# Latent attention: head 0's projections between the value tiles, the prompt's values behind the second scores, output-weight remainders one tile later

### Which function is being tuned?

```python
q_lat, kv_lat, k_rope = split(h @ w_in)                 # 384, 256 and 64 columns
q = rms_norm(q_lat) @ w_q_b                             # per head 128 plain and 64 rotary columns
k_nope, v = split(rms_norm(kv_lat) @ w_kv_b)            # per head 128 and 128 columns
s = q_nope @ k_nope.T + q_rope @ k_rope.T
p = softmax(s / sqrt(192))
y = concat_heads(p @ v) @ w_out
```

### What does the change do?

The keys and queries of head 0 get banks of their own (2 and 3 for the keys, 0 and 1 for the queries) and are projected behind the value tiles 1 and 2, with ScalarE's copies placed in the same order. The sixth value tile (the prompt's) moves behind the second scores of head 0 and into banks 2 and 3; head 1's keys wait for its copies. The waits ahead of the scores are set to match. On VectorE the subtractions that make the remainders of the output weights (`split_out`) are called one query tile later within the heads; ScalarE's rounding of these weights stays where it was.

```diff
@@ -279,6 +279,7 @@
         GATE_BANK = (6, 7, 6, 7)
         DIAG = PR.rearrange("p a n -> p (a n)")[:, KVL:KVL + 2 * HALF].rearrange("p (j n) -> p j n", j=2)
         QL_BANK = (4, 4, 6, 4, 4)
+        PROJECTED_BANK = ((2, 0), (2, 2))
         KV_ORDER, KV_BANK = (1, 2, 3, 0, 4, 5), (5, 5, 7, 7, 5, 5)
         take = carve(WLAST, 2 * SLOT)
         LATN = take(NT, WIN)
@@ -1142,13 +1143,12 @@
                         keys_turned(5)
                     if t >= 2:
                         rotary_hi(t - 2)
-                for kt in range(NK):
+                def values(kt):
+
                     for half in range(2):
                         act.wait_ge(MA["vv_mm"], 2 * kt + half + 1)
                         dst = B1[:, kt, half * HALF:(half + 1) * HALF] if kt < NT else VP[:, half * HALF:(half + 1) * HALF]
-                        act_copy(dst, ps[:, 6 + half, :]).then_inc(MA["vv_ev"], 1)
-                    if kt < 2:
-                        rotary_hi(NT - 2 + kt)
+                        act_copy(dst, ps[:, (6 if kt < NT else 2) + half, :]).then_inc(MA["vv_ev"], 1)
 
                 def exps(h, t):
                     n = NT * h + t
@@ -1164,8 +1164,8 @@
                 def projected(h, n):
 
                     act.wait_ge(MA["kn_mm"], 2 * h + n + 1)
-                    dst = (KN_HI, QN_HI)[n][:, h % 2, :]
-                    act_copy(dst, ps[:, 2:4, :].rearrange("p a n -> p (a n)")[:, 0:(NK * P, TOK)[n]]).then_inc(MA["kn_hi"], 1)
+                    dst, bank = (KN_HI, QN_HI)[n][:, h % 2, :], PROJECTED_BANK[h > 0][n]
+                    act_copy(dst, ps[:, bank:bank + 2, :].rearrange("p a n -> p (a n)")[:, 0:(NK * P, TOK)[n]]).then_inc(MA["kn_hi"], 1)
 
                 def split_out(h, t):
                     if (h, t) in WO_SPLITS:
@@ -1178,8 +1178,13 @@
                 def heads_hi(t, lo, hi):
                     act_copy(OT_HI[t][:, lo * P:hi * P].rearrange("p (h t) -> p h t", t=P), OT[:, lo:hi, t * P:(t + 1) * P]).then_inc(MA["ot_hi"], 1)
 
-                projected(0, 0)
-                projected(0, 1)
+                for kt in range(NT):
+                    values(kt)
+                    if kt < 2:
+                        rotary_hi(NT - 2 + kt)
+                    if kt in (1, 2):
+                        projected(0, kt - 1)
+
                 def weights_across(h, t):
 
                     act.wait_ge(MA["pt_tr"], NT * h + t + 1)
@@ -1195,6 +1200,8 @@
                     for t in range(NT):
                         if t < 3:
                             exps(h, t + 1)
+                        if t == 0 and h == 0:
+                            values(NT)
                         if t in (1, 2) and h + 1 < MH:
                             projected(h + 1, t - 1)
                         weights_across(h, t)
@@ -1801,8 +1808,8 @@
 
                 def projected_lo(h, n):
                     dve.wait_ge(MA["kn_hi"], 2 * h + n + 1)
-                    to = slice(0, (NK * P, TOK)[n])
-                    rest((KN_LO, QN_LO)[n][:, h % 2, :], ps[:, 2:4, :].rearrange("p a n -> p (a n)")[:, to], (KN_HI, QN_HI)[n][:, h % 2, :]).then_inc(MA["kn_ev"], 1)
+                    to, bank = slice(0, (NK * P, TOK)[n]), PROJECTED_BANK[h > 0][n]
+                    rest((KN_LO, QN_LO)[n][:, h % 2, :], ps[:, bank:bank + 2, :].rearrange("p a n -> p (a n)")[:, to], (KN_HI, QN_HI)[n][:, h % 2, :]).then_inc(MA["kn_ev"], 1)
 
                 def split_out(h, t):
                     if (h, t) in WO_SPLITS:
@@ -1854,7 +1861,7 @@
                             scores_max(h + 1, 0)
                         if t == 0 and h:
                             head_out(h - 1, 0)
-                        split_out(h, t)
+                        split_out(*((h, t - 1) if t else (h - 1, NT - 1)))
                         if h == MH - 1 and t == 0:
                             heads_lo(1, 0, 0, 4)
                 split_out(MH, 0)
@@ -2466,18 +2473,14 @@
 
                 pe.wait_ge(w_in[4], base[4] + 32)
                 pe.wait_ge(gate_ev, 12)
-                for kt in range(NK):
+                def values(kt):
+
                     for half in range(2):
-                        if kt >= 1:
+                        if 1 <= kt < NT:
                             pe.wait_ge(MA["vv_ev"], 2 * kt + half - 1)
                         for c in range(2):
-                            last = mm(ps[:, 6 + half, :], KVT[:, c, kt * P:(kt + 1) * P], WV_[:, c, 4 * half:4 * half + 4, :], c == 0, c == 1)
+                            last = mm(ps[:, (6 if kt < NT else 2) + half, :], KVT[:, c, kt * P:(kt + 1) * P], WV_[:, c, 4 * half:4 * half + 4, :], c == 0, c == 1)
                         last.then_inc(MA["vv_mm"], 1)
-                    if kt < 2:
-                        rotary_tr(NT - 2 + kt)
-                pe.wait_ge(MA["qrt_ev"], NT)
-                pe.wait_ge(MA["vv_ev"], 2 * NK)
-                pe.wait_ge(MA["lat_rstd"], 2)
 
                 def scores(h, t):
 
@@ -2501,6 +2504,8 @@
                     if h == 0:
                         pe.wait_ge(w_in[0], base[0] + 48)
                     for n, (lo, hi) in enumerate(((0, HALF), (HALF, NK * P))):
+                        if h == 1:
+                            pe.wait_ge(MA["vv_ev"], 2 * NT + n + 1)
                         if h >= 2:
                             pe.wait_ge(MA["o_ev"], 2 * (h - 2) + n + 1)
                         for c in range(2):
@@ -2508,10 +2513,11 @@
                     last.then_inc(MA["kn_mm"], 1)
 
                 def project_queries(h):
-                    pe.wait_ge(MA["kn_ev"], 2 * h + 1)
+                    if h:
+                        pe.wait_ge(MA["kn_ev"], 2 * h + 1)
                     for n, (lo, hi) in enumerate(((0, HALF), (HALF, TOK))):
                         for c in range(3):
-                            last = mm(ps[:, 2 + n, 0:hi - lo], WQB[h // 4][:, c, h % 4, 0:P], QLT[:, c, lo:hi], c == 0, c == 2)
+                            last = mm(ps[:, PROJECTED_BANK[h > 0][1] + n, 0:hi - lo], WQB[h // 4][:, c, h % 4, 0:P], QLT[:, c, lo:hi], c == 0, c == 2)
                     last.then_inc(MA["kn_mm"], 1)
 
                 def head_out(h, part):
@@ -2537,8 +2543,18 @@
                         last = tr(ps[:, kt // 4, (kt % 4) * P:(kt % 4 + 1) * P], PR[:, n % 2, kt * P:(kt + 1) * P])
                     last.then_inc(MA["pt_tr"], 1)
 
+                values(0)
+                rotary_tr(NT - 2)
+                values(1)
+                rotary_tr(NT - 1)
                 project_keys(0)
+                values(2)
                 project_queries(0)
+                values(3)
+                values(4)
+                pe.wait_ge(MA["qrt_ev"], NT)
+                pe.wait_ge(MA["lat_rstd"], 2)
+
                 def out_heads(t, ks):
 
                     for half in range(2):
@@ -2565,7 +2581,12 @@
                 pe.wait_ge(MA["kn_ev"], 2)
                 scores(0, 0)
                 for h in range(MH):
+                    if not h:
+                        pe.wait_ge(MA["vv_ev"], 2 * NT)
                     scores(h, 1)
+                    if not h:
+                        pe.wait_ge(MA["kn_ev"], 1)
+                        values(NT)
                     if h:
                         head_out(h - 1, 0)
                     weights_across(h, 0)
```

### What does the profiler show before the change?

One profiled execution on the slowest core, in us unless ns is written; L12 is line 12 of the kernel. 1 busy time (PEld: TensorE's weight loads), 2 busy tenths in 40 slices (PEclk: granted clock), 3 DMA queues, 4 the chain that ended last, 5 costly groups with the idle time before them and its releaser, 6 DMA issues.

```text
span 2270.1 us, 26654 instructions
## 1 busy us (share of the span) xinstructions
PE 2168.4 (96%) x9810; PEld 1496.1 (66%) x9810; DVE 1670.5 (74%) x1899; ACT 1238.7 (55%) x1317; POOL 203.7 (9%) x246
## 2 busy tenths in 40 slices
PE   5999999999998999999999899998989999999995
PEld 3867868768764666666666555777856666666663
DVE  4684775765768888888988654444478988888986
ACT  4312212213225788788787544444457788788773
POOL 1000000000022011111001020000121001110011
PEclk9999999999999999999999999999999999999998
DMA  8533444434526999999999600001079999999992
GB/s 284 167 121 112 139 130 140 149 102 149 158 66 242 355 400 400 397 385 381 392 379 377 243 19 22 3 35 39 3 287 359 405 400 388 391 384 380 384 384 119
DMA packets 176974, 548.71 MB, mean 242 GB/s; under 512 B 14214, under 2 KB 27067, under 8 KB 176891
## 3 DMA queue, kind: packets, MB, share of 16 engines
q1 hardware_dynamic: 169594, 525.83, 62.1%
q0 software_dynamic: 4992, 17.57, 3.0%
q10 hardware_dynamic: 2304, 4.20, 0.5%
HBM read 521.96 MB, written 25.59 MB: 241 GB/s over the span
## 4 chain that ended last, share of the span: by engine, by line
PE 90%; DVE 4%; ACT 3%; SPq 1%; issue 1%; DMA 1%; POOL 1%; POOLq 0%; ACTq 0%; DVEq 0%
PE ps L1892 86%; PE ps L1895 4%; DMA RING_RAW<-in_ret_w_in_dram 1%; DMA B<-xn_rows,ROWI 0%; SPq L454 0%; ACT W_HI L349 0%; DVE B L1363 0%; POOL SMALL L643 0%; DVE X L1364 0%; ACT W L349 0%; DVE B L1338 0%; POOL SMALL L642 0%; ACT QN_HI L349 0%; SPq L452 0%; DVE B L1670 0%
## 5 line engine op out<-in xcount | busy, mean ns | idle before, releaser
L1625 DVE TENSOR_TENSOR W_LO<-RAW_W,W_HI 128x2048 fp32r<-128x2048 f32 x384 | 872.9, 2294 | 138.7 <-ACT W_HI L349 134.7
L349 ACT ACTIVATE W_HI<-RAW_W 128x2048 fp32r<-128x2048 f32 x384 | 731.2, 1918 | 181.9 <-PE ps L1892 155.8
L1892 PE MATMUL ps<-W_HI,XET_HI 128*80 128x512 f32 x1024 | 322.6, 397 | 6.5 <-DVE B L1666 5.8
L1892 PE MATMUL ps<-W_LO,XET_HI 128*80 128x512 f32 x1024 | 319.7, 393 | 0.0
L1892 PE MATMUL ps<-W_HI,XET_LO 128*80 128x512 f32 x1024 | 319.3, 393 | 0.0
L1892 PEld LDWEIGHTS ps<-W_HI,XET_HI 128*80 128x80 f32 x1024 | 151.1, 149 | 89.8 <-DVE B L1666 6.7
L1892 PEld LDWEIGHTS ps<-W_LO,XET_HI 128*80 128x80 f32 x1024 | 152.5, 149 | 85.6 <-issue 1.2
L1892 PEld LDWEIGHTS ps<-W_HI,XET_LO 128*80 128x80 f32 x1024 | 152.1, 149 | 84.3 <-issue 0.9
L1320 DVE SCALAR_TENSOR_TENSOR ADA_SUM<-ADA_RAW,NCOL,ADA_SUM 128x512 f32<-128x512 f32 x280 | 191.3, 746 | 0.6 <-DMA ADA_RAW<-in_ada_w_dram 0.4
L1892 PE MATMUL ps<-W_HI,HTE_HI 128*80 128x512 f32 x512 | 167.9, 404 | 8.6 <-issue 8.6
L1892 PE MATMUL ps<-W_LO,HTE_HI 128*80 128x512 f32 x512 | 163.4, 395 | 0.0
(11 more groups left out here) (283 smaller groups left out, 3203.1 us busy)
## 6 DMA issues: line engine op xcount, KB each, us to landing
RAW_W<-in_moe_w_gate_dram SPq DMA_DIRECT2D x128, 1024.0 KB, 6.8
RAW_W<-in_moe_w_up_dram SPq DMA_DIRECT2D x128, 1024.0 KB, 6.8
RAW_W<-in_moe_w_down_dram SPq DMA_DIRECT2D x128, 1024.0 KB, 7.6
ADA_RAW<-in_ada_w_dram SPq DMA_DIRECT2D x80, 512.0 KB, 3.7
RING_RAW<-in_ret_w_in_dram SPq DMA_DIRECT2D x48, 512.0 KB, 4.8
W<-in_ada_w_dram SPq DMA_DIRECT2D x4, 2048.0 KB, 14.3
RING_RAW<-in_ret_w_out_dram SPq DMA_DIRECT2D x16, 512.0 KB, 4.7
mix_rows<-B SPq DMA_DIRECT2D x10, 512.0 KB, 8.5
```

What stands on the lines that cost most here:

```text
L349: return nc.scalar.activation(out, in_, ACT.Copy, scale=scale)
L1625: V_.tensor_tensor(W_LO[:, slot], RAW_W[:, slot], W_HI[:, (place + i) % HSLOTS].bitcast(F32), ALU.subtract).then_inc(MS_["lo"], 1)
L1892: return T.matmul(out, lhsT, rhs, start=first, stop=last)
```

### How fast was the old version?

| | us |
|---|---|
| median of three runs | 2269.82 |
| the three runs | 2271.91, 2269.51, 2269.82 |
| profiled execution, span of core 0 | 2270.1 |
| TensorE busy in it | 2168.4 (96%) |
| VectorE busy in it | 1670.5 (74%) |
| ScalarE busy in it | 1238.7 (55%) |

### What was expected?

TensorE's matmuls set attention's pace, and the change acts on the gaps between them: 8 + 4.5 + 2 = 14.5 us, less 1 us, giving 2256 us, 8 times in 10 between 2250 and 2263.

### Did it help?

The kernel now needs 0.64% less time.

The changed kernel takes 2256.05 us (median of four runs, 2255.80 to 2256.90) beside 2270.86 us for the kernel before in the same comparison. The ratio is 0.9936, 95% interval 0.9922 to 0.9950: 0.64% faster. The forecast was 2256 us, in 2250 to 2263. The profiled execution has a span of 2254.1 us, before 2270.1 us. The one of the changed kernel is its run of 2255.90 us. That run was slower than the median, which is why the spans differ by 16.0 us and the medians by 14.8 us.

A forecast was written before the change was run, and what follows sets the result against it.

The forecast's parts named there:

- Head 0: Start of attention: TensorE's waits of 1.9, 1.7 and up to 2.7 us go, with most of 1.7 us of clock; about 8 us.
- The clock in head 0: Behind the waits at attention's start: granted clock averaging 0.86 over 12 us costs about 1.7 us, most of which goes.
- Heads 5 and 7: Output weights in attention: subtracting one query tile later ends VectorE's waits for ScalarE's rounding; counted 4.5 us and 2 us.
- a later subtraction: Head 7 of attention: the first output products now wait for output weights' remainders subtracted later; 1 us taken back.
- The shift to the end: Behind attention: the expert stage starts from attention's output, so the shift should reach the end; 14.5 us less 1 us.

### Why was the prediction right?

The kernel became faster because the change takes away three stalls of TensorE in attention: the waits at the start of head 0, one of 3.2 us in head 5, and those of head 7. By the traces attention is 19.05 us shorter: 9.54, 5.03 and 4.46 us in these three places, and nothing in the heads between (80.97 and 80.95 us for four of them). The time fell from 2270.86 to 2256.05 us, by 14.8 us; the forecast took 13.5 us from 2269.82 us and came to 2256 us.

- **Head 0: right mechanism.** The forecast put 6.3 us on three waits (for the keys' remainder, the queries' remainder and the first softmax) and 1.7 us on the slowed clock behind them. With the prompt's values put back ahead of the first scores, head 0 lost 2.91 us: that is the fill of the first softmax. With the old order of head 0 and only the weights' remainders moved, head 0 took 44.35 us; with the projections between the value tiles but the prompt's values first, 39.31 us, and the clock behind the waits was 1.00 in both. The projections' new place and banks are worth the difference, 5.04 us; place and banks were not tried apart. So the order is worth 2.91 + 5.04 = 7.95 us at full clock. The three waits that I counted were 6.3 us; I had left out a pause of 0.7 us ahead of the keys. The remaining 0.95 us stand in no row of waits.
- **The clock in head 0: not tied to these waits.** The kernel before lost 1.6 us to it, but with the same waits in place and only the remainders moved the granted clock stayed at 1.00. That term was counted as if the waits always brought it.
- **Heads 5 and 7: right mechanism, head 7 under-sized.** The forecast said that VectorE waited for ScalarE's rounding while the keys' remainder and the scaled weights stood behind it. With the remainders alone moved, the kernel took 2262.94 us and both heads have the lengths of the changed kernel (20.25 and 22.34 us); with the remainders alone put back into the changed kernel, it took 2264.84 us and the 3.2 us wait in head 5 is there again. Head 5 was put at 4.5 us and gave 5.03. Head 7 was put at 2 us less 1 us for a later subtraction; it gave 4.46 us, of which 25.75 - 22.35 = 3.4 us are left when the clock stays up. The forecast had gone by the longest wait for scaled weights there (2.5 us) where all of them came to 3.4 us, and the new wait is 0.5 us, not 1.
- **The parts add up, within the noise.** With only head 0 changed the ratio of the times is 0.9972, with only the remainders moved 0.9963; their product is 0.9935, and both together measured 0.9936. The intervals of the two are 2 to 3 us wide to each side, so an overlap of that size would not show. In the traces there is one: each part alone shortens attention by 10.74 and 11.12 us, both together by 19.05 us, because the falls of the clock in heads 0 and 7 of the kernel before are missing with either part alone, and so are counted twice.
- **The shift to the end: not in full.** The forecast let the whole gain reach the end. In the profiled execution 3.9 us of 19.05 are given back in the routing stage and the first expert, without a change in their code. In the routing stage TensorE runs filler products, whose results nobody reads, until the experts' rows are picked. The clock held on them (1.00, before 0.66), they ended early, and behind a wait of 1.6 us it fell to 0.51, the lower of its two levels (1.2 of 2.4 GHz) for practically the whole stretch, on products in the chain. That stage took 30.70 instead of 27.88 us. With the prompt's values put back ahead of the first scores, and the same code in this stage, the clock fell on the fillers again and the stage took 27.90 us.

So the three stalls were rightly named, but that the total came within 1.3 us of the forecast is partly luck. The order gave 7.95 us in head 0, the 3.2 us wait in head 5 and 3.4 us in head 7, together 14.6 us; the forecast had 6.3 + 3.2 + 2 = 11.5 us for the same waits, some 3 us for the clock, and nothing lost behind. What attention gained beyond the waits by the clock (19.05 - 14.6 = 4.5 us) is nearly what the stages behind lost by it (3.9 us). That these two always cancel is not shown; each run has its own places.

The Trainium skill ("TensorE: Matmul & The Clock Gate", Part 1: The HAM clock gate) says that the window in which the chip judges activity is free-running and does not begin with the kernel, so that the point of a change varies. The traces agree as far as they go: the same waits of head 0 came with a granted clock of 0.70 over five microseconds in one run and 1.00 in another. What in these runs moved the fall was not tried by itself, and that a filler stretch without the 1.6 us wait would hold the clock stays open: with two more filler products the clock fell early, on the fillers, and the time was 2255.76 us.

### What carries over to other kernels?

When an engine in strict program order has to wait for a partner's result that nobody needs yet, move that instruction to a place where the result is already there: here one line on VectorE, one query tile later, took 8.3 us off the kernel's time (2271.21 to 2262.94 us). At the seam between two stages, put work that depends on neither between a projection and its use, with banks of its own for each projection, and keep one independent block back for the first latency of the next stage. Count the waits in such a sum and keep what the clock adds apart, since it may fall elsewhere after the change.

### What did the hardware show that I had not expected?

The same waits can come with and without a fall of the granted clock. Head 0 with unchanged waits lost 1.59 us to it in one run and nothing in another. In the routing stage it fell on fillers in three runs (27.9 us) and behind them, on the chain, in two others (30.7 and 31.3 us). Fillers that run at full clock end sooner (11.3 instead of 13.0 us) and can leave bare the wait that they were to cover (1.6 us).
